# Modulation made pair by pair, and the first projection tiles taken two contraction tiles at a time

### What is the reference?

```python
mp = (jax.nn.silu(c_ctx) @ ada_w[i] + ada_b[i]).reshape(6, D_MODEL)
ms = (jax.nn.silu(c) @ ada_w[i] + ada_b[i]).reshape(-1, 6, 1, D_MODEL)
hp = xp * (1.0 + mp[1]) + mp[0]          # context
hs = xs * (1.0 + ms[:, 1]) + ms[:, 0]    # latent tokens
...
xu, z = jnp.split(h @ w_in, 2, axis=-1)  # in the mLSTM mixer of layer 0
xc = jax.nn.silu(_dwconv(xu, conv_w, conv_b))
q, k, v = blockdiag(xc, w_q), blockdiag(xc, w_k), blockdiag(xu, w_v)
gates = jnp.concatenate([q, k, v], axis=-1) @ w_gates + b_gates
```

### What does the change do?

The eight modulation tiles are taken in the order 0, 4, 1, 5, 2, 6, 3, 7, and after each pair (a shift and its scale tile) VectorE makes the modulation of two contraction tiles and ScalarE modulates those two tiles of `hT`. The first four output tiles of the projection occupy four PSUM banks at once and get two contraction tiles at a time, eight matmuls in a group (`first_tiles`): the first three groups stand in TensorE's program behind the units 3, 5 and 7, the fourth behind the last turn. The four weight slabs that they need are fetched into memory that the values `a_v` occupy later, two ahead of modulation slab 4 and two ahead of slab 12, and no longer through the ring. The transposed tokens come in two transfers in place of one. The memory fill that the first unit waits for is put first on GpSimd. The other twelve output tiles are made as before. Not shown below: `sem("pads")` becomes further steps of `sem("consts")` in three places.

```diff
@@ -76,6 +76,7 @@
 ZT = 8
 SQ_LAG = 14
 AHEAD = 13
+ADA_ORDER = (0, 4, 1, 5, 2, 6, 3, 7)
 
 
 def program(nc, i_, o_):
@@ -377,9 +378,9 @@
             for q in quarters:
                 slabs.append((kind, w[q, tile]))
 
-        for tile in range(KD):
-            add("ada", ada_w, tile)
-        for i in range(2 * KD):
+        for u in range(KD):
+            add("ada", ada_w, ADA_ORDER[u])
+        for i in range(4, 2 * KD):
             add("xu", a_in, i // 2, (i % 2,))
         for h in range(H):
             for d in range(2):
@@ -508,6 +509,10 @@
         def slot(n):
             return ring[:, (n % RING) * SLAB:(n % RING + 1) * SLAB]
 
+        def first_slab(half, s):
+            o = (2 * half + s) * SLAB
+            return v_r[:, o:o + SLAB]
+
 
         slab_in = [sem(f"slab_in{s}") for s in range(RING)]
         landed = [16 * (n // RING + 1) for n in range(len(slabs))]
@@ -597,18 +602,36 @@
             def used(n):
                 slab_free[n] = (filled, n_filled[0])
 
-            mod_key = [None]
-
-            def ada_turn(s):
-
-                if s == 0:
-                    mod_key[0] = claim(pe, "mod", bank=5, freed_at=(sem("mod_ready"), 1))[0]
-                pe.wait_ge(read("ada"), s + 1)
+            mod_at = {}
+
+            def ada_turn(u):
+
+                if u % 2 == 0:
+                    mod_at[u // 2] = claim(pe, "mod", bank=5 - u // 2 % 2, freed_at=(sem("mod_ready"), u // 2 + 1))
+                key, ps = mod_at[u // 2]
+                pe.wait_ge(read("ada"), u + 1)
                 for j in (0, 1):
-                    c = 2 * (2 * s + j)
-                    last = mm(banks[5][:, c:c + 2], ada_rows(s)[:, P * j:P * j + P], pick[:, 0:2], start=True, stop=True)
-                finish(last, mod_key[0] if s == KD - 1 else None)
-                group["turned", s] = n_filled[0]
+                    c = 2 * (2 * (u % 2) + j)
+                    last = mm(ps[:, c:c + 2], ada_rows(u)[:, P * j:P * j + P], pick[:, 0:2], start=True, stop=True)
+                finish(last, key if u % 2 else None)
+                group["turned", u] = n_filled[0]
+
+            first_keys = []
+
+            def first_tiles(p):
+
+                if p == 0:
+                    first_keys.extend(claim(pe, "in") for _ in range(4))
+                if p % 2 == 0:
+                    pe.wait_ge(sem("first_in"), 32 * (p // 2 + 1))
+                pe.wait_ge(sem("h_ready"), 2 * p + 2)
+                for i, (key, ps) in enumerate(first_keys):
+                    w = v3(first_slab(p // 2, i // 2), 4)
+                    for k in (2 * p, 2 * p + 1):
+                        last = mm(ps[:, 0:T], w[:, k % 4, P * (i % 2):P * (i % 2) + P], hT[:, k, :], start=k == 0,
+                                  stop=k == KD - 1, skip_group_check=True)
+                    if p == 3:
+                        finish(last, key)
 
             def ada_unit(bank):
@@ -931,13 +954,18 @@
 
             pe.wait_ge(sem("consts"), 1)
             pe.wait_ge(sem("csil_ready"), 1)
-            for s in range(KD):
-                ada_unit(6 + s % 2)
-                if s:
-                    ada_turn(s - 1)
+            for u in range(KD):
+                ada_unit(6 + u % 2)
+                if u == 1:
+                    pe.wait_ge(sem("consts"), 2)
+                if u:
+                    ada_turn(u - 1)
+                if u >= 3 and u % 2:
+                    first_tiles((u - 3) // 2)
             ada_turn(KD - 1)
-            for s in range(8):
-                project("in", "xu", lambda k: pe.wait_ge(sem("h_ready"), k + 1) if s == 0 else None)
+            first_tiles(3)
+            for s in range(2, 8):
+                project("in", "xu", lambda k: None)
             ring_banks[0] = 6
@@ -1380,6 +1408,12 @@
                     norm_rows(1)
                 if n == h0_at:
                     sp.dma_start(b_h0.rearrange("p d c -> p (d c)"), i_["state_ssd"]).then_inc(sem("h0_in"), 16)
+
+                if n in (4, 12):
+                    if n == 12:
+                        sp.wait_ge(sem("first_in"), 32)
+                    for s in range(2):
+                        sp.dma_start(first_slab(n // 8, s), a_in[n // 8, s]).then_inc(sem("first_in"), 16)
 
                 for l, m in early.get(n, ()):
                     weights(l, m)
@@ -1411,9 +1445,8 @@
                 ins.then_inc(sem("pool_step"), 1)
                 pool.wait_ge(sem("pool_step"), n_link[0])
 
+            pl.memset(csil[:, 2 * KD:], 0.0).then_inc(sem("consts"), 1)
             pl.memset(ones[:, :], 1.0)
-
-            pl.memset(csil[:, 2 * KD:], 0.0)
             pl.memset(gates_w[:, 3 * KE * 16:], 0.0)
             pl.memset(route_all[:, DEPTH * KD * 20:], 0.0)
             pl.memset(mean_col[:, :], 1.0 / D)
@@ -1448,7 +1481,7 @@
                                   pattern=[[4, 32], [0, 4]], channel_multiplier=-1))
             pl.memset(ones[:, 0:1], 1.0).then_inc(sem("consts"), 1)
             pl.memset(a_cbuf.rearrange("p k t -> p (k t)"), 0.0)
-            pl.memset(xu_r, 0.0).then_inc(sem("pads"), 1)
+            pl.memset(xu_r, 0.0).then_inc(sem("consts"), 1)
             pool.wait_ge(slab_in[AHEAD % RING], 16 * (AHEAD // RING + 1))
             for dst, name in ((a_wq.rearrange("p q k c -> p (q k c)"), "a_w_qkv"), (gates_w[:, 0:3 * KE * 16], "a_w_gates"),
                               (b_gates[:, :], "a_b_gates"), (m0[:, :], "state_mlstm_m"),
@@ -1610,7 +1643,10 @@
                 act.wait_ge(sem("act_step"), n_link[0])
 
             act.dma_start(par[:, 0, :], i_["par"][:, 0:P]).then_inc(sem("c_in"), 16)
-            act.dma_start(hT.rearrange("p k t -> p (k t)"), i_["x_turned"]).then_inc(sem("par_in"), 16)
+            for half in range(2):
+                act.dma_start(hT[:, 4 * half:4 * half + 4, :].rearrange("p k t -> p (k t)"),
+                              i_["x_turned"][:, 4 * T * half:4 * T * half + 4 * T]).then_inc(
+                    sem(("xt_in", "par_in")[half]), 16)
             act.dma_start(par[:, 1:5, :].rearrange("p i c -> p (i c)"), i_["par"][:, P:5 * P]).then_inc(sem("par_in"), 16)
             act.wait_ge(sem("c_in"), 16)
             ac(csil[:, 0:2 * KD].rearrange("p (k v) -> p v k", v=2), par[:, 0, 96:112].rearrange("p (v k) -> p v k", v=2),
@@ -1622,18 +1658,23 @@
                     act.wait_ge(filled, group["turned", s - 2])
                 ac(ada_rows(s), ps[:, 0:256], ACT.Copy).then_inc(read("ada"), 1)
 
-            for s in range(8):
-                ada_row(s)
-            act.wait_ge(sem("mod_ready"), 1)
-            act.wait_ge(sem("par_in"), 32)
-            for k in range(KD):
-                for v, (t0, t1) in enumerate(STREAMS):
-                    last = ac(hT[:, k, t0:t1], hT[:, k, t0:t1], ACT.Identity, bias=mod[:, 0, k, v:v + 1],
-                              scale=mod[:, 0, 8 + k, v:v + 1])
-                last.then_inc(sem("h_ready"), 1)
-
-
-            act.wait_ge(sem("pads"), 1)
+            def first_h(p):
+                act.wait_ge(sem("mod_ready"), p + 1)
+                act.wait_ge(*((sem("xt_in"), 16) if p < 2 else (sem("par_in"), 32)))
+                for k in (2 * p, 2 * p + 1):
+                    for v, (t0, t1) in enumerate(STREAMS):
+                        last = ac(hT[:, k, t0:t1], hT[:, k, t0:t1], ACT.Identity, bias=mod[:, 0, k, v:v + 1],
+                                  scale=mod[:, 0, 8 + k, v:v + 1])
+                    last.then_inc(sem("h_ready"), 1)
+
+            for u in range(KD):
+                ada_row(u)
+                if u and u % 2 == 0:
+                    first_h(u // 2 - 1)
+            first_h(3)
+
+
+            act.wait_ge(sem("consts"), 3)
 
             def conv_silu(c, cbuf, bias, out, ready):
                 act.wait_ge(sem("conv_ready"), c + 1)
@@ -2020,10 +2061,14 @@
 
             def ada():
 
-                ps = await_bank(dve, "mod", 0)
-                link(ve.tensor_tensor(out=mod[:, 0, 0:16, :], in0=ps[:, 0:32].rearrange("p (j v) -> p j v", v=2),
-                                      in1=bc(par[:, 0, 0:16], 2), op=ALU.add))
-                ve.tensor_scalar(mod[:, 0, 8:16, :], mod[:, 0, 8:16, :], 1.0, None, ALU.add).then_inc(sem("mod_ready"), 1)
+                for p in range(4):
+                    ps = await_bank(dve, "mod", p)
+                    turned = ps[:, 0:8].rearrange("p (s j v) -> p s j v", s=2, v=2)
+                    a, b = 2 * p, 8 + 2 * p
+                    ve.tensor_tensor(out=mod[:, 0, a:a + 2, :], in0=turned[:, 0], in1=bc(par[:, 0, a:a + 2], 2), op=ALU.add)
+                    ve.scalar_tensor_tensor(out=mod[:, 0, b:b + 2, :], in0=turned[:, 1], scalar=1.0,
+                                            in1=bc(par[:, 0, b:b + 2], 2), op0=ALU.add,
+                                            op1=ALU.add).then_inc(sem("mod_ready"), 1)
 
             n_summed = [0]
@@ -2072,8 +2117,8 @@
                         link(ve.tensor_scalar(mod[:, l, a:b, :], mod[:, l, a:b, :], 1.0, None, ALU.add))
 
```

(8 more changed lines are left out.)

### What did one profiled run look like?

How to read it: one execution, slowest core, us unless ns; L and a number is a source line. 1 busy time by engine, 2 the same in 40 slices (tenths; PEclk the granted TensorE clock), 3 DMA queues, 4 the chain that set the end, 5 groups by cost and what they waited for, 6 DMA issues and landing times.

```text
span 1298.6 us, 14659 instructions
## 1 busy us (share of the span) xinstructions
PE 1200.2 (92%) x5122; PEld 636.7 (49%) x5122; DVE 719.2 (55%) x1573; ACT 381.5 (29%) x828; POOL 216.9 (17%) x311
## 2 busy tenths in 40 slices
PE   6999989999999999899878899989999998899974
PEld 3555554664556444543324465656666543533321
DVE  0497676332472398731127894467886687551114
ACT  1434332222400101311115443445546310411111
POOL 5122400000010010002324200012334110010401
PEclk9999998889999999999988899999999999999996
DMA  9664112228495295499956532234434699199973
GB/s 379 251 210 162 66 33 98 97 89 250 174 393 195 84 373 206 167 418 425 425 217 244 206 119 81 98 110 151 150 119 154 230 365 401 49 398 425 425 273 145
DMA packets 76596, 287.54 MB, mean 221 GB/s; under 512 B 7676, under 2 KB 19196, under 8 KB 62700
## 3 DMA queue, kind: packets, MB, share of 16 engines
q1 hardware_dynamic: 42128, 185.35, 37.1%
q0 software_dynamic: 16928, 63.59, 13.3%
q10 hardware_dynamic: 17468, 37.67, 8.1%
HBM read 258.16 MB, written 28.43 MB: 221 GB/s over the span
## 4 chain that ended last, share of the span: by engine, by line
PE 62%; DVE 13%; DMA 11%; issue 8%; ACT 4%; SPq 1%; POOL 0%; ACTq 0%; DVEq 0%; POOLq 0%
PE bank L635 20%; PE bank L824 6%; DMA ring<-in_moe_gu 5%; PE bank L655 4%; PE bank L1040 4%; DVE arena L2041 3%; PE bank L1227 3%; PE bank L844 3%; PE bank L1076 2%; DVE arena L2654 2%; DMA arena<-in_ada_wT 2%; PE bank L928 2%; PE bank L970 2%; DMA ring<-in_b_w_out 2%; PE bank L1068 1%
## 5 line engine op out<-in xcount | busy, mean ns | idle before, releaser
L635 PE MATMUL bank<-hT,ring 128*128 128x384 f32 x896 | 299.0, 495 | 9.1 <-ACT arena L1649 4.8
L635 PEld LDWEIGHTS bank<-hT,ring 128*128 128x128 f32 x896 | 172.0, 194 | 128.3 <-issue 9.1
L655 PE MATMUL bank<-ring,arena 128*128 128x512 f32 (+1 forms) x512 | 172.3, 601 | 5.4 <-DMA ring<-in_b_w_out 3.3
L2041 DVE SCALAR_TENSOR_TENSOR arena<-arena 128x1024 f32<-128x1024 f32 x94 | 126.7, 1348 | 18.5 <-DMA arena<-in_ada_wT 11.4
L2082 DVE SCALAR_TENSOR_TENSOR arena<-arena,par 128x388 f32<-128x388 f32 x160 | 99.5, 624 | 59.6 <-ACT arena L1649 54.7
L655 PEld LDWEIGHTS bank<-ring,arena 128*128 128x128 f32 (+1 forms) x512 | 71.6, 193 | 96.2 <-issue 84.4
L824 PE MATMUL bank<-arena,hT 128*64 128x512 f32 (+2 forms) x384 | 101.2, 605 | 0.9 <-issue 0.9
L1227 PE MATMUL bank<-hT,ring 128*128 128x384 f32 x256 | 97.5, 507 | 0.8 <-ACT arena L1649 0.8
L1476 POOL DMA_DIRECT2D arena<-in_ada_wT x74 | 39.4, 535 | 243.0 <-DVE arena L2041 234.1
L1576 POOL TENSOR_TENSOR arena<-arena 128x192 f32<-128x192 f32 x64 | 42.8, 699 | 209.2 <-PE bank L1260 154.4
L2726 DVE TENSOR_TENSOR arena<-arena 128x1024 f32<-128x1024 f32 x32 | 41.6, 1301 | 35.3 <-ACT arena L1931 35.3
(11 more groups left out here) (430 smaller groups left out, 1674.1 us busy)
## 6 DMA issues: line engine op xcount, KB each, us to landing
arena<-in_moe_gu SPq DMA_DIRECT2D x50, 1024.0 KB, 15.7
arena<-in_ada_wT POOLq DMA_DIRECT2D x74, 512.0 KB, 6.1
arena<-in_moe_dn SPq DMA_DIRECT2D x28, 1024.0 KB, 16.1
ring<-in_b_w_in SPq DMA_DIRECT2D x40, 512.0 KB, 3.5
ring<-in_a_w_in SPq DMA_DIRECT2D x32, 512.0 KB, 6.9
ring<-in_moe_gu SPq DMA_DIRECT2D x14, 1024.0 KB, 18.7
arena<-acs_rows ACTq DMA_DIRECT2D x32, 384.0 KB, 3.6
yg<-arena ACTq DMA_DIRECT2D x18, 512.0 KB, 8.1
```

What stands on the lines that cost most here:

```text
L635: last = mm(keys[j][1][:, 0:T], w[:, k, P * j:P * j + P], hT[:, 4 * half + k, :], start=half == 0 and k == 0, stop=half == 1 and k == 3, s ...
L655: last = mm(keys[t][1][p:p + tokens.shape[1], :], tokens, w[:, j, :], start=k == 0, stop=k == KE - 1, skip_group_check=True)
L2041: ins = ve.scalar_tensor_tensor(out=products, in0=column_slot(i), scalar=1.0, in1=rows[:, v, :], op0=ALU.mult, op1=ALU.mult, accum_out=mod ...
```

### How fast was the old version?

| | |
|---|---|
| time, median of three runs | 1299.94 us (1296.19 to 1303.88) |
| profiled execution, span | 1298.6 us |
| busy over the span: TensorE, VectorE, ScalarE | 92%, 55%, 29% |
| 0 to 20 us: TensorE busy, share of the DMA engines, moved | 10.13 us, 0.91, 361 GB/s |
| 20 to 40 us: TensorE busy, share of the DMA engines, moved | 18.29 us, 0.90, 350 GB/s |
| 80 to 105 us: TensorE busy, VectorE busy | 25.00 us, 23.89 us |
| chain that ended last, start: waiting for modulation slabs | 2.20 to 13.07 us |
| the same, then: one unit of two slabs; its turn | 1.87 us; 0.95 us |

### What did the forecast say?

VectorE was taken to bound the stretch to the gates: its first convolution near 56 us, its end at about 128, the gates moved from 124.5 to 129; about 4.7 us more gave 1304.5 us, range 1298 to 1311.

### What happened to the run time?

The kernel needs nearly the same time, 0.33% more.

| | before | after the change |
|---|---|---|
| time, median of 20 runs each | 1300.92 us (1296.19 to 1305.71) | 1305.76 us (1301.73 to 1310.23) |
| ratio after to before, 95% interval | | 1.0033 (1.0021 to 1.0046) |
| span of the profiled execution | 1298.6 us | 1306.4 us |
| first convolution on VectorE starts | 46.13 us | 55.95 us |
| TensorE leaves the projection | 119.49 us | 121.52 us |

The change makes the kernel 0.33% slower, 4.3 us of 1300.92 (the medians are 4.8 us apart). At the gate matmuls the two traces are 3.8 us apart, and at the first matmuls of the projection back to the model's width they are 3.9 apart (431.8 and 435.7 us). What the profiled pair differs by behind that, up to the 7.8 us of the spans, lies inside the several microseconds by which executions of one kernel differ.

A forecast was written before the change was run, and what follows sets the result against it.

The forecast's parts named there:

- That VectorE sets the end: Up to the gate matmuls: VectorE, with only some 6 us idle until 123.5, sets when they start, moving them from 124.5 to 129.
- The times of VectorE: VectorE's convolutions: first near 56 us, second near 59, twelve periods of 5.15 and three convolutions of 2.52 ending at about 128.
- The price of a tile: VectorE's convolution loop: convolutions with the column sums take about 5.15 us for each tile.
- the forecast 4.7: Whole kernel: the gates' delay passes through a loop without slack on TensorE, about 4.7 us more, 1304.5 us.
- That TensorE has little idle time to fill, and ends the projection some 2 us later: Start of the projection: only 1.7 us pass before it begins at 34.74; TensorE ends it some 2 us later than before.
- A last group at 53.4 us: Projection's first four tiles: VectorE (0.4) and four activations (0.44 us each) after the last turn bring the last group to about 53.4.
- The wait for modulation slabs behind the first two slabs fetched ahead: Modulation units on TensorE: at 1.4 us a slab, the third and fourth units wait some 2.7 us more.
- Units and turns at 2.81 us, groups at 5.1 us, no gaps: TensorE before the last group: eight units with turns at 2.81 us, three groups at 5.1 us, gapless, ending near 51 us.

### Why was the prediction right?

**The main cause.** With the change, 26 matmuls (all eight contraction tiles of four output tiles, up to the end of the first one) stand ahead of the first finished output tile, where there were 12. VectorE, which adds the convolution's taps to each tile, starts at 55.95 us in place of 46.13. Before, it had only about 6 us of idle time from there to the gates, so 3.8 of the 9.8 us reach the gate matmuls (128.32 in place of 124.52), and these carry them on. The kernel takes 4.3 us more by the ratio of 1.0033 (1.0021 to 1.0046); the medians are 1305.76 and 1300.92 us. With the pairwise modulation alone and no groups of four, VectorE started at 43.81 us, the gates at 122.11, and the time was 0.9987 of before (0.9968 to 1.0006). With groups of two tiles VectorE started at 46.01, the gates at 123.71, and the time was 1.0004 of before (0.9987 to 1.0021).

**That VectorE sets the end.** Right. With 4.2 us of VectorE's work taken out and the same work on TensorE the gates started at 126.11 us, 2.2 us earlier than with the change, and VectorE again waited for the fifteenth tile (2.08 us). With three added matmuls in TensorE's last pause, in an execution in which TensorE left the projection at 118.56 us (3.0 us earlier than with the change, and earlier than the 119.49 of before it), the gates started only 1.3 us earlier and still 2.5 us later than before the change. VectorE's last convolution ended 1.7 us earlier there; the other 0.4 us went to matmuls just ahead of the gates that ran at the lower clock. The two limits lie close together: without its late start VectorE would again wait for the fifteenth tile, which TensorE delivers 2.0 us late. So relieving VectorE alone returns about 1.8 of the 3.8 us. An earlier end of TensorE returns nothing while VectorE runs without a gap; that is read from the traces and was not run by itself.

**The times of VectorE.** The forecast was a first convolution near 56 us, a second near 59, an end at about 128, the gates at 129 (129.4 with its terms unrounded). Measured: 55.95, 58.73, 127.3, 128.32. The price of a tile, 5.15 us, was slightly high: eleven periods from 63.77 to 119.62 us are 5.08 us each, since waits of 0.27 us that VectorE had at three tiles before were gone. Over twelve tiles that is the 0.9 us between the forecast 4.7 and the 3.8 at the gates.

**That TensorE has little idle time to fill, and ends the projection some 2 us later.** It ended 2.03 us later, but the 2 us don't follow from the prediction's own terms, and the match is luck. A last group at 53.4 us and 104 matmuls of 0.64 us end at 120.0, only 0.5 us later than the 119.49 of before. Measured, the last group started earlier than forecast, at 52.64 us, and then took 7.0 us to the next matmul in place of 5.1, at the lower clock. The wait for modulation slabs behind the first two slabs fetched ahead was put at 2.7 us and measured 2.3 (the turn behind the fourth unit stood at 21.90 us against 19.61 without that fetch).

**Units and turns at 2.81 us, groups at 5.1 us, no gaps.** This step was wrong in both directions, and the errors nearly cancelled. The units with their turns behind the first group took 1.54 us (29.90 to 31.44), which gave back 4 times 1.27, 5.1 us. The three groups ahead of the last turn took 7.19, 5.43 and 7.09 us, 19.7 in place of 15.3, and two waits for ScalarE, 0.68 and 0.77 us, had been left out: 5.9 us more. The last turn ended at 50.4 us, where 51 was forecast. What had been missed is TensorE's clock. In the third and fourth groups the granted clock was 0.64 and 0.71, that is, part of the stretch at the lower of its two levels, 1.2 in place of 2.4 GHz, after units, turns and pauses of 0.77 and 2.22 us. The Trainium skill, "TensorE: Matmul & The Clock Gate", Part 1, section "What's actually happening", says that the lower level is the default and that activity releases it. The trace agrees as far as the pace shows it: the same unit took 1.93 us until the first group had run and 1.07 us behind it.

**What stays open.** Of the 4.3 us, 3.8 stand at the gates; the other 0.5 (1.0 by the medians) is within the interval of the measurement (2.7 to 6.0 us) and was not sought. That the time came nearer to the forecast of 4.7 us more than the gates did to theirs is in part luck. What lowers TensorE's clock in one execution and not in another stays open too.

### What carries over to other kernels?

Filling a producer's pauses by spreading its first outputs over the whole contraction delays the first of them, and a consumer that is nearly full then pays for the difference less its own idle time, as VectorE did here. Before reordering, count the producer's work ahead of the first finished output and look up the consumer's idle time behind it: here 14 matmuls, about 9 us, against 6 us. Making inputs ready in pairs and keeping the outputs one after another brought the start of the projection forward by 2.0 us at no such price.

### What did the runs show of the hardware that had not been expected?

- The same unit of sixteen 128x256 matmul records took 1.93 us ahead of the first group and 1.07 us behind it; the turns fell from 1.01 to 0.61 us. In the kernel before, TensorE is busy by the records for 19.88 of the 20 us from 13 to 33 us, and yet its units and turns ran at the slow pace there (1.94 and 1.02 us).
- The column of the granted clock shows 1.00 from 24 to 28 us, where ten records pass in 4 us as they do at 0.64. Early in the span, durations told the clock and the column didn't. The Trainium skill, "TensorE: Matmul & The Clock Gate", section "Seeing it yourself", says that the recorded clock events have been observed to be unreliable on trn2. These rows agree.
- Whether the third group ran slow was not a property of the kernel: with nothing changed ahead of it on TensorE, it took 7.09 us in two executions and 5.40 in a third.
